# The order of the attention steps, from a list of fixed weights or from a calculation of each engine's ends

## The diff under test

The function that made the order for TensorE and the one that made VectorE's are replaced by one, which keeps the calculated end of each job on each engine, of each gather's landing, and takes from the prompt or the sample stream whichever can start first. It gives both orders. Nothing else of the program differs: the instructions of each job, the buffers, the waits and GpSimd's order of gathers are the same.

```diff
--- before.py
+++ after.py
@@ -193,51 +193,151 @@
     return (0, HN) if kind[2] == "P" else (HN, HN)
 
 
-def vector_cost(job):
-
-    kind, a = job[0], job[1:]
-    if kind == "pi":
-        return 0.17 * (a[0] + 1) + 0.15
-    if kind == "qk":
-        return 0.5 * (a[0] // H + 1) + 0.5
-    return {"gcP": 16.0, "cv": 1.5, "croot": 0.9, "cn": 0.7, "cbP": 0.45, "cbS": 0.45, "abP": 1.45, "QK": 1.0, "PT": 0.2, "PV": 0.8}.get(kind, 0.0)
+TENSOR = {"T": 1.75, "QK": 3.2, "EX": 0.0, "PT": 0.8, "PV": 3.0, "OS": 1.0}
+SCALAR = {"ncS": 0.7, "ncP": 0.7, "gcP": 0.5, "gcS": 0.5, "gaP": 0.5, "gaS": 0.5, "cv": 0.7, "cn": 4.2, "pv": 0.3, "cbP": 0.5, "cbS": 0.5, "abP": 0.7,
+          "T": 1.15, "EX": 1.9, "PT": 0.5, "croot": 1.5}
+VECTOR = {"cstat": 1.2, "cnorm": 0.8, "csilu": 0.8, "cbP": 0.45, "cbS": 0.45, "abP": 1.5, "max": 1.1, "sum": 0.2, "om": 0.8, "weigh": 0.5, "conv": 1.03, "bias": 0.4}
 
 
 def interleaved():
 
-    rest, pieces = prompt_jobs(), sample_jobs()
-    jobs, first = [], []
-    while rest[0][0] != "pi":
-        first.append(rest.pop(0))
-    units = [rest.pop(0) for _ in range(next(i for i, j in enumerate(rest) if j[0] == "gaP"))]
-    pe = dve = rounds = 0.0
+    prompt, sample = prompt_jobs(), sample_jobs()
+    jobs, vector_order, ring, slots = [], [], [], []
+    pe, act, dve, pool = 0.0, 0.0, 6.0, 0.5
+    pe_end, act_end, dve_end, landed = {}, {}, {}, {}
+    waiting = [("conv", c, w) for c in range(PCONV, CC) for w in range(CW)]
+
+    def width(job):
+        return (job[1] if job[0] in ("pi", "round") else job[1] // H) + 1
+
+    def vector_time(job):
+        return {"pi": 0.15 + 0.15 * width(job), "unit": 0.4 + 0.28 * width(job), "round": 0.3 + 0.27 * width(job)}.get(job[0], VECTOR.get(job[0], 0.0))
+
+    def background(until):
+        nonlocal dve
+        while waiting and dve + vector_time(waiting[0]) <= until:
+            vector_order.append(waiting.pop(0))
+            dve += vector_time(vector_order[-1])
+
+    def vector(job, ready):
+        nonlocal dve
+        background(ready + 0.4)
+        dve = max(dve, ready) + vector_time(job)
+        vector_order.append(job)
+        dve_end[job] = dve
+        if waiting and waiting[0][0] != "conv":
+            background(dve + vector_time(waiting[0]) + 0.01)
+
+    def settle(last):
+        nonlocal dve
+        while any(last(job) for job in waiting):
+            vector_order.append(waiting.pop(0))
+            dve += vector_time(vector_order[-1])
+
+    asked = [("T", 0, j) for j in range(GQ)]
+    for g in range(NGR):
+        ahead = [("T", g + 1, j) for j in range(GQ)] if g + 1 < NGR else []
+        asked += ahead[:3] + [("PV", g)] * GQ + ahead[3:]
+
+    def gather():
+        nonlocal pool
+        while asked:
+            kind, g = asked[0][:2]
+            free = (kind, g - 1) + asked[0][2:]
+            if g and free not in pe_end:
+                break
+            pool = max(pool, pe_end.get(free, 0.0) + 0.3) + 2.5
+            landed[asked.pop(0)] = pool + 2.3
+
+    def start(job):
+        kind, a = job[0], job[1:]
+        t = pe
+        if kind not in MICRO and len(ring) >= RING:
+            t = max(t, act_end[ring[-RING]])
+        if kind == "T":
+            t = max(t, landed[job])
+        elif kind == "QK":
+            t = max(t, act_end[("T", a[0], GQ - 1)], dve_end.get(("om", a[0] - 1), 0.0))
+        elif kind == "PT":
+            t = max(t, act_end[("EX", a[0])])
+        elif kind == "PV":
+            t = max(t, act_end[("PT", a[0])], landed[job])
+        elif kind == "OS":
+            t = max(t, dve_end[("om", a[0])])
+        elif kind == "pi" and a == (1, 0):
+            t = max(t, dve + sum(vector_time(j) for j in waiting) - 4)
+        elif kind == "pt":
+            t = max(t, dve_end[("weigh", a[0])])
+        elif kind == "pv":
+            t = max(t, act_end[("pt", a[0])])
+        elif kind == "cv" and a[0] == 0:
+            t = max(t, dve)
+        elif kind == "cn":
+            t = max(t, dve_end[("cnorm", a[0])])
+        elif job == ("cbP", 0, 0):
+            t = max(t, dve_end[("csilu", NT - 1)])
+        return t
+
+    def scalar(ready, took):
+        nonlocal act
+        act = max(act, ready) + took
+        return act
 
     def put(job):
-        nonlocal pe, dve, rounds
+        nonlocal pe
+        kind, a = job[0], job[1:]
+        pe = pe_end[job] = start(job) + (TENSOR[kind] if kind in TENSOR else cost(job))
         jobs.append(job)
-        pe += cost(job)
-        dve += vector_cost(job)
-        if job[0] == "pi" and job[2] == H - 1:
-            rounds += TOPP // 8
-        if vector_cost(job) and rounds:
-            rounds -= 1
-            dve += 1.1
-    while pe < 14:
-        put(first.pop(0))
-    for job in first + units:
-        put(job)
-        while dve > pe + 6 and pieces:
-            put(pieces.pop(0))
-    per, credit = sum(cost(j) for j in rest) / max(1, len(pieces)), 0.0
-    for piece in pieces:
-        jobs.append(piece)
-        credit += per
-        while rest and credit > 0:
-            credit -= cost(rest[0])
-            jobs.append(rest.pop(0))
-    return jobs + rest
-
-
+        if kind not in MICRO:
+            ring.append(job)
+        ready = pe
+        if kind in ("pi", "qk", "cbP", "cbS", "abP"):
+            if len(slots) >= 4:
+                old = slots[-4]
+                ready = max(ready, pe_end[("pt", old[1])] if old[0] == "qk" and ("pt", old[1]) in pe_end else dve_end.get(old, 0.0))
+            slots.append(job)
+        if kind in ("pi", "qk", "pt"):
+            act_end[job] = scalar(ready, 0.2 + 0.12 * width(job))
+        elif kind == "EX":
+            act_end[job] = scalar(dve_end[("max", a[0])], SCALAR[kind])
+        elif kind == "croot":
+            act_end[job] = scalar(dve_end[("cstat", a[0])], SCALAR[kind])
+        elif kind in SCALAR:
+            act_end[job] = scalar(ready, SCALAR[kind])
+        done = act_end.get(job, pe)
+        if kind == "pi":
+            if a == (1, 0):
+                settle(lambda j: j[0] == "conv")
+            vector(job, done)
+            if a[1] == H - 1:
+                waiting.extend([("round", a[0], r) for r in range(TOPP // 8)] + [("bias", a[0])])
+        elif kind == "qk":
+            u = a[0]
+            settle(lambda j: j[0] == "bias" and j[1] <= u // H)
+            vector(("unit", u), done)
+            for v in [u - 1] * (u > 0) + [u] * (u == UNITS - 1):
+                vector(("weigh", v), scalar(dve_end[("unit", v)], 0.6))
+        elif kind in ("cv", "croot", "cn"):
+            vector(({"cv": "cstat", "croot": "cnorm", "cn": "csilu"}[kind], a[0]), done)
+        elif kind in ("cbP", "cbS", "abP"):
+            vector(job, done)
+        elif kind in ("QK", "PT", "PV"):
+            ready = {"QK": pe, "PT": act_end.get(("EX", a[0])), "PV": pe}[kind]
+            vector(({"QK": "max", "PT": "sum", "PV": "om"}[kind], a[0]), ready)
+        gather()
+    gather()
+    while prompt or sample:
+        tied = bool(jobs) and jobs[-1][0] == "qk" and jobs[-1][1] >= 2
+        if not sample or (tied and prompt):
+            put(prompt.pop(0))
+        elif not prompt:
+            put(sample.pop(0))
+        else:
+            put((sample if start(sample[0]) <= start(prompt[0]) + 0.3 else prompt).pop(0))
+    return jobs, vector_order + waiting
+
+
+ATTENTION, VJOBS = interleaved()
 WO_ORDER = (0, 3, 1, 2)
 
 
@@ -273,7 +373,7 @@
         for c in range(2):
             jobs += [("gcP", g, c), ("gcS", g, c)]
     jobs += [("offs",)]
-    jobs += interleaved()
+    jobs += ATTENTION
     jobs += [("oT",)]
     jobs += [("abS", g, c) for g in range(4) for c in range(2)]
     jobs += [("pT", t) for t in range(NT)]
@@ -298,46 +398,6 @@
 P5 = JOBS.index(("oT",))
 
 
-def vector_jobs():
-
-    jobs, taps, rounds = [], [("conv", c, w) for c in range(PCONV, CC) for w in range(CW)], []
-    ahead = 0.0
-
-    def add(*job):
-        jobs.append(job)
-        if rounds:
-            jobs.append(rounds.pop(0))
-
-    for job in JOBS[P4:P5]:
-        kind, a = job[0], job[1:]
-        if kind == "pi":
-            jobs += taps
-            taps = []
-            add(*job)
-            if a[1] == H - 1:
-                rounds += [("round", a[0], r) for r in range(TOPP // 8)] + [("bias", a[0])]
-        elif kind == "qk":
-            while any(j[0] == "bias" and j[1] <= a[0] // H for j in rounds):
-                jobs.append(rounds.pop(0))
-            add("unit", a[0])
-            if a[0]:
-                add("weigh", a[0] - 1)
-            if a[0] == UNITS - 1:
-                add("weigh", a[0])
-        elif kind in ("cv", "croot", "cn"):
-            add({"cv": "cstat", "croot": "cnorm", "cn": "csilu"}[kind], a[0])
-        elif kind in ("cbP", "cbS", "abP"):
-            add(*job)
-        elif kind in ("QK", "PT", "PV"):
-            add({"QK": "max", "PT": "sum", "PV": "om"}[kind], a[0])
-        ahead += cost(job)
-        while taps and ahead > 0:
```

(6 more changed lines are left out.)

## What the kernel has to compute

```python
def attend_selected(q, kg, vg, valid):
    logits = jnp.einsum('bqhd,bqkhd->bqhk', q, kg).astype(jnp.float32) * (HEAD_DIM ** -0.5)
    logits = jnp.where(valid[:, :, None, :], logits, -jnp.inf)
    p = jax.nn.softmax(logits, axis=-1).astype(vg.dtype)
    return jnp.einsum('bqhk,bqkhd->bqhd', p, vg)

def sparse_attention_sample(q, k_new, v_new, qi, ki_new, wi, cache_k, cache_v, cache_kidx, page_table, layer):
    ...
    kg = jnp.where(sel, cache_k[layer, phys, off], gather_rows(k_new, nidx))
    vg = jnp.where(sel, cache_v[layer, phys, off], gather_rows(v_new, nidx))
    return attend_selected(q, kg, vg, valid)
```

## Where the time went without the edit

| | |
|---|---|
| time, median of three | 1553.54 us (1551.14 to 1558.43) |
| the profiled execution | 1552.44 us, span 1550.6 us |
| TensorE busy, whole span | 1297.5 us (84%) |
| VectorE, ScalarE, GpSimd busy | 719.3, 452.2, 558.7 us |
| gathers of cached keys / values | 128 / 128, 980 ns each on GpSimd |
| mean granted TensorE clock | 0.918 |

### Its profile

How to read it: one execution, slowest core, us unless ns; L and a number is a source line. 1 busy time by engine, 2 the same in 40 slices (tenths; PEclk the granted TensorE clock), 3 DMA queues, 4 the chain that set the end, 5 groups by cost and what they waited for, 6 DMA issues and landing times.

```text
span 1550.6 us, 19149 instructions
## 1 busy us (share of the span) xinstructions
PE 1297.5 (84%) x7392; PEld 812.4 (52%) x7392; DVE 719.3 (46%) x1364; ACT 452.2 (29%) x932; POOL 558.7 (36%) x519
## 2 busy tenths in 40 slices
PE   5699997799578756658999999999989899999950
PEld 5624775577334333325665645888774454554420
DVE  2429999997547654534520022244251122222228
ACT  1540151642224334375552331213110111111110
POOL 1300295985565664540025431000004343444320
PEclk9899999899878887779999998999999999999985
DMA  7601211223565564540226545215509999999943
GB/s 249 227 1 56 83 55 54 73 63 102 158 177 159 164 176 136 146 130 24 68 63 215 172 123 170 73 55 206 195 5 358 418 391 416 376 407 415 406 173 101
DMA packets 87896, 272.95 MB, mean 176 GB/s; under 512 B 17303, under 2 KB 49767, under 8 KB 76855
## 3 DMA queue, kind: packets, MB, share of 16 engines
q1 hardware_dynamic: 49776, 157.25, 26.6%
q0 software_dynamic: 35552, 111.22, 22.8%
q10 hardware_dynamic: 2479, 3.27, 0.7%
HBM read 292.55 MB, written 22.98 MB: 203 GB/s over the span
## 4 chain that ended last, share of the span: by engine, by line
PE 49%; DVE 20%; DMA 10%; another core or an unknown queue 7%; ACT 6%; issue 5%; POOL 3%; SPq 0%; POOLq 0%; ACTq 0%; DVEq 0%
PE ps L1336 7%; PE ps L1015 6%; PE ps L1200 5%; PE ps L1192 5%; DVE arena L1725 4%; PE ps L1360 4%; DVE arena L1724 4%; DVE arena L1726 4%; PE ps L1021 4%; DMA arena<-in_w_dn,arena 4%; PE ps L1044 3%; PE ps L1079 2%; DMA arena<-in_w_pp 1%; POOL arena L891 1%
## 5 line engine op out<-in xcount | busy, mean ns | idle before, releaser
L1015 PE MATMUL ps<-arena 128*128 128x288 f32 (+4 forms) x1216 | 313.3, 422 | 14.6 <-ACT arena L1532 12.8
L1015 PEld LDWEIGHTS ps<-arena 128*128 128x128 f32 (+1 forms) x1216 | 226.9, 198 | 98.4 <-issue 32.9
L915 POOL DMA_INDIRECT arena<-in_cache_k,arena x128 | 125.4, 980 | 245.8 <-PE ps L1044 188.7
L1336 PE MATMUL ps<-arena 128*64 128x256 f32 x1568 | 191.4, 387 | 4.8 <-DVE arena L2088 2.4
L1044 PE MATMUL ps<-arena 128*128 128x128 f32 x512 | 85.6, 315 | 85.0 <-ACT arena L1438 64.8
L1336 PEld LDWEIGHTS ps<-arena 128*64 128x64 f32 x1568 | 109.8, 139 | 83.9 <-issue 28.6
L925 POOL DMA_INDIRECT arena<-in_cache_v,arena x128 | 125.4, 980 | 75.7 <-PE ps L1082 40.9
L1406 ACT ACTIVATE arena<-ps 128x256 f32<-128x256 f32 (+6 forms) x148 | 61.0, 419 | 289.9 <-PE ps L1200 62.1
L1021 PE MATMUL ps<-arena 128*128 128x256 f32 (+5 forms) x640 | 126.5, 359 | 2.7 <-ACT arena L1541 1.3
L1044 PEld LDWEIGHTS ps<-arena 128*128 128x128 f32 x512 | 67.6, 162 | 110.2 <-issue 98.1
L964 POOL DMA_INDIRECT arena<-scr_x,arena x49 | 49.8, 1017 | 193.3 <-DVE arena L2082 178.7
(11 more groups left out here) (317 smaller groups left out, 1705.3 us busy)
## 6 DMA issues: line engine op xcount, KB each, us to landing
arena<-in_w_gu SPq DMA_DIRECT2D x32, 2048.0 KB
arena<-in_w_dn SPq DMA_DIRECT2D x32, 1024.0 KB
arena<-in_w_in SPq DMA_DIRECT2D x20, 1024.0 KB
arena<-in_w_o SPq DMA_DIRECT2D x4, 1024.0 KB, 5.3
arena<-in_w_pg SPq DMA_DIRECT2D x4, 1024.0 KB
arena<-scr_ypair SPq DMA_DIRECT2D x4, 1024.0 KB, 6.3
arena<-in_x_prompt SPq DMA_DIRECT2D x4, 512.0 KB, 12.0
scr_h<-arena SPq DMA_DIRECT2D x4, 512.0 KB, 4.2
```

Source lines behind the costliest of these rows:

```text
L915: pl.indirect_dma_start(kunit[:, 2 * j + t, :], None, I["cache_k"], bass.IndirectOffsetOnAxis(ap=offs[:, t, n:n + 1], axis=0)).then_inc(k_ ...
L1015: mm = nc.tensor.matmul(out, w[:, k], hT[:, k, a:b], start=(k == 0), stop=(k == KC - 1))
L1336: mm = nc.tensor.matmul(PS[2 + p % 2][64 * half:64 * half + 64, 0:2 * P], xT[:, p % 3, j, 64 * h:64 * h + 64], w[:, k, half, :], start=(k ...
```

## A guess before measuring

Two floors: TensorE's 434.7 us of busy time and sixteen groups' gathers, 320 us, nearer 400 with waits. Idle time 64 us less, busy time 5 less, prompt chains 4 more: 65 off 1553.5 gives 1489 us, range 1450 to 1537.

## On the chip

New time over old: 1.0409, so slower.

The changed kernel takes 1619.59 us (median of four, 1615.96 to 1620.65) against 1555.99 us for the kernel before on the same chip (1551.14 to 1559.60): a ratio of 1.0409, 95% interval 1.0376 to 1.0442. It is slower by 64 us. The changed file has the same statements 60 lines lower: L1044 of before is L1104 of after, L1061 is L1121, L1907 is L1967.

A forecast was written before the change was run, and what follows sets the result against it.

The forecast's parts named there:

- TensorE idles 119 us of the stage's 554: Between the first projections' end (near 398 us) and the output projection (near 952), TensorE idles 119 us, nearly all early.
- these waits are for gathered rows: In that stretch TensorE's idle time was read as waits for gathered cache rows, avoidable by placing sample pieces when rows land.
- the waits of 9.9 and 12.4 us in the chain: Waits of 9.91 and 12.36 us in one stretch, ended by no recorded instruction, taken as waits for gathered cache rows.
- the work was badly mixed: Gather-bound sample groups stand close together in the first half, dense prompt work has the second; no work is missing.
- GpSimd rests 96 us: GpSimd sits once for 96.1 us before its key gathers, because no sample group is turned while prompt units run.
- of 119 idle us about 55 would be left: TensorE's idle time before the output projection falls from 119 to about 55 us under the new order.
- a term of 64 us gained: The expected saving of TensorE idle time between the first projections and the output projection: 64 us.
- busy time shrinks by 5 us with a better clock: TensorE's busy time before the output projection falls by 5 us, with the clock held by fewer gaps.
- later stages move with this one: Stages from the output projection on wait for this one's end and should move with it, by 65 us.
- The way to be slower that was named: Calculated ends miss, early pieces block three in-order engines, last groups lack prompt work: 1590 us; slower by over 0.5%: 0.10.

## Afterwards

### Why the prediction was wrong

**The measured cause.** The change makes the kernel slower by 4.1%, 1619.6 against 1556.0 us, because it runs all sixteen sample groups as early as it can and so takes the last five away from the gate products. With those five groups alone put back beside the gate products, the time is 1568.8 us, 1.3% over before: 2.8 of the 4.1 points. The rest is VectorE's calculated order (1561.5 us, 0.7% over before, once that is undone too) and what is left of the change, the calculated order of the first eleven groups.

**Why a group is dear away from the gates.** Just after a group's value products GpSimd issues ten gathers, and what TensorE works on while they land is signalled late: the logits take 2.9 us without the burst, but their signal comes after 9.3 us on average with it, and the copy of the next turned keys starts 12.9 us after the end of the one before. With the value gathers of fifteen groups left out the signal came after 3.3 us, TensorE's wait for those copies fell from 97.2 to 16.8 us, and the kernel took 1501.1 us. With the value gathers issued after the logits instead, the logits were signalled in 4.1 us, other signals became late, and the time was 1617.7 us. So the hold belongs to the burst and moves with it. Dense products that need no answer from another engine cover it. The gate products are such work: in the kernel before, one of them was signalled 3.2 us late during a burst, and TensorE paused for less than 1 us at a time. Beside them the last five groups and the rest of the eleventh cost some 71 us at a full clock, in the changed kernel some 134 us at a clock of 0.75 (estimates from the stretches).

**Point by point.**

- *That TensorE idles 119 us of the stage's 554, almost all of it in the first part*: read rightly.
- *That these waits are for gathered rows, which an order can avoid by placing a piece when its rows have landed.* This is the step that failed. The prediction took the waits of 9.9 and 12.4 us in the chain for missing rows. But in the kernel before no wait of TensorE in this stage was ended by a gather; 64.8 of the 85.0 us that it idled before key turnings were ended by ScalarE's copies, and the wait of 12.4 us ended, for ScalarE and VectorE at once, as a burst of gathers of rows for later work had landed. What they waited for was a late signal of TensorE. The changed kernel's calculation has the same error: it lets the logits end in 3.2 us and the second key turning follow without the copy before it. With these two ends corrected the time fell to 1581.0 us, and the key turning's wait for the copies from 97.2 to 13.8 us; part of the idle time moved to other places.
- *That the work was badly mixed, since GpSimd rests 96 us while the dense work has the second half.* Wrong in sign. During that rest TensorE was busy for 96.4 of 108 us, at a clock of 0.95. The gate products behind it were where a group ran at some 12 us; in the changed kernel they run with no group beside them, 88 us that cover nothing.
- *That of 119 idle us about 55 would be left.* It became 162: a term of 64 us gained was in truth 43 us lost.
- *That busy time shrinks by 5 us with a better clock.* It rose by 19 us. The granted clock up to 860 us is 0.77; of its two levels, 1.2 and 2.4 GHz, the lower one so fills 462 x 0.23 x 2 = 212 us, where before it filled 382 x 0.17 x 2 = 130 us up to 780 us. In the wait for a copy from 786.4 to 795.9 us the clock fell from 1.00 to 0.50 at about 790 us, stayed there to 802, with TensorE busy again for the last six, and was back at 1.00 from 806; once the groups had ended it stayed at 1.00. The Trainium skill, TensorE: Matmul & The Clock Gate, section HAM oscillation — how this bites in real kernels, describes a matmul kernel that drops back to the low clock at each wait for data; this trace agrees, with its waits of 9.5 us for a copy in place of data.
- *That later stages move with this one*: right; they take 208 us in both up to the expert blocks.
- *The way to be slower that was named*, calculated ends that miss the real ones and leave early pieces in the way, was of the right kind, at 1590 us (eight times 5 us on 1553.5 make 1594) and a chance of 10%. Its second half, last groups at the end with no prompt work beside them, was the reverse of what came: the prompt work was left with no groups.

The Trainium skill, SBUF — State Buffer, section SBUF: two separate sides, says that a DMA and a compute operation cannot slow each other. The runs here can't say at which place TensorE is held, nor, since the end of a product is calculated in the profile, whether the product itself or only its signal is late. They show that leaving out value gathers frees it; whether the issue on GpSimd or the traffic does it was not separated. For an order the measurement decides: the two do not run side by side for free here.

### What to carry to other kernels

Before work is taken from beside a dense stretch because it "could run earlier", price it there and where it would go: here a group cost some 12 us beside the gate products and some 22 us away from them. In an order that is calculated ahead, take each engine's end from when its waiters start, not from where the record of the instruction ends: here they were 6 us apart for the logits of a group. That alone would not have saved this order, which with its two ends corrected was still 2.1% slower: it puts every group as early as it can and leaves the densest work alone at the end. And where a wait is put down to no instruction, look at what else is in flight at that moment before calling it missing data.

### What the runs showed that was not expected

- A burst of ten gathers from GpSimd (eight of values, two of keys, 256 KB each, 12.2 us to issue) delays the signals of TensorE's instructions that run meanwhile: for the same 20 logits products 2.9 us without the burst, up to 11.2 us with it (13.4 us for group 0). In the case shown the held copy starts at 795.14 us, and the transfers end between 795.0 and 795.5.
- The hold is in the kernel before as well: there the signal of the logits comes 8.1 us after their start on average over groups 1 to 15.
- The hold follows the burst when that is moved, and the time stays the same: 1617.7 against 1619.6 us.
- With the value gathers of fifteen groups left out, the same sixteen groups and the prompt work between them take 352 us instead of 462, and the granted clock over them is 0.86 instead of 0.77.
